# Last index picks on VectorE, three value blocks without row steps, and a normalisation spread over the last eight blocks

**Profile.** One profiled execution on the slowest core, in us unless ns is written; L12 is line 12 of the kernel. 1 busy time (PEld: TensorE's weight loads), 2 busy tenths in 40 slices (PEclk: granted clock), 3 DMA queues, 4 the chain that ended last, 5 costly groups with the idle time before them and its releaser, 6 DMA issues.

```text
span 4080.6 us, 62627 instructions
## 1 busy us (share of the span) xinstructions
PE 3864.0 (95%) x24143; PEld 3738.7 (92%) x24143; DVE 2592.7 (64%) x3356; ACT 1325.4 (32%) x1620; POOL 801.8 (20%) x514
## 2 busy tenths in 40 slices
PE   8988988979988988999999999999999999999996
PEld 6788987979965988999899999999999999999996
DVE  3423223352264336668888667777898889889895
ACT  3343212131253113232355422222333333333333
POOL 0000020020000002017600012222433333344430
PEclk9989988989999999999999999999999999999998
DMA  6541322213453222234455699999999999999993
GB/s 222 206 121 52 95 59 66 75 48 93 150 210 93 81 74 53 82 107 146 133 187 186 243 381 393 401 396 380 396 403 409 390 397 403 380 399 398 399 385 132
DMA packets 419889, 941.42 MB, mean 231 GB/s; under 512 B 27428, under 2 KB 300512, under 8 KB 367640
## 3 DMA queue, kind: packets, MB, share of 16 engines
q1 hardware_dynamic: 368160, 565.79, 40.4%
q0 software_dynamic: 51616, 374.19, 22.7%
HBM read 865.84 MB, written 72.77 MB: 230 GB/s over the span
## 4 chain that ended last, share of the span: by engine, by line
PE 74%; DVE 12%; DMA 8%; ACT 3%; issue 2%; DVEq 1%; POOL 0%; SPq 0%; ACTq 0%; POOLq 0%
PE pp L197 25%; PE pp L1133 23%; PE pp L1180 6%; DMA p_f<-p_scr 5%; PE pt L1180 3%; PE pl L1180 3%; DVE gbuf L1945 3%; PE pt L1107 2%; PE pp L808 2%; DVE v_lo L1968 2%; DVE xs_r L1949 1%; DMA u_raw<-in_peer_ut 1%; DVE p_lo L1972 1%; PE pt L808 1%; PE pp L875 1%
## 5 line engine op out<-in xcount | busy, mean ns | idle before, releaser
L1133 PE MATMUL pp<-h_hi,ut_hi 128*128 128x384 f32 x2048 | 704.1, 344 | 1.4 <-DVE ut_lo L1851 1.4
L1133 PE MATMUL pp<-h_lo,ut_hi 128*128 128x384 f32 x2048 | 690.8, 337 | 0.0
L1133 PE MATMUL pp<-h_hi,ut_lo 128*128 128x384 f32 x2048 | 689.0, 336 | 0.0
L212 DVE TENSOR_TENSOR w_lo<-raw,w_hi 128x2048 fp32r<-128x2048 f32 x120 | 274.8, 2291 | 426.4 <-ACT w_hi L207 426.4
L1509 ACT ACTIVATE v_hi<-v_raw 128x1024 fp32r<-128x1024 f32 x256 | 272.0, 1062 | 696.7 <-PE pp L1180 393.1
L1851 DVE TENSOR_TENSOR ut_lo<-u_raw,ut_hi 128x1024 fp32r<-128x1024 f32 x256 | 333.4, 1305 | 248.3 <-ACT ut_hi L1478 169.2
L1968 DVE TENSOR_TENSOR v_lo<-v_raw,v_hi 128x1024 fp32r<-128x1024 f32 x256 | 313.2, 1223 | 133.7 <-ACT v_hi L1509 133.7
L1133 PEld LDWEIGHTS pp<-h_hi,ut_hi 128*128 128x128 f32 x2048 | 385.9, 188 | 2.1 <-DVE ut_lo L1851 1.7
L1133 PEld LDWEIGHTS pp<-h_lo,ut_hi 128*128 128x128 f32 x2048 | 385.8, 188 | 0.0
L1133 PEld LDWEIGHTS pp<-h_hi,ut_lo 128*128 128x128 f32 x2048 | 385.1, 188 | 0.0
L207 ACT ACTIVATE w_hi<-raw 128x2048 fp32r<-128x2048 f32 x120 | 229.3, 1911 | 421.3 <-PE pp L197 299.3
(11 more groups left out here) (385 smaller groups left out, 7869.1 us busy)
## 6 DMA issues: line engine op xcount, KB each, us to landing
u_raw<-in_peer_ut SPq DMA_DIRECT2D x256, 512.0 KB, 5.9
v_raw<-in_peer_v SPq DMA_DIRECT2D x256, 512.0 KB, 7.8
p_f<-p_scr SPq DMA_DIRECT2D x256, 192.0 KB, 10.3
raw<-in_w_in SPq DMA_DIRECT2D x24, 1024.0 KB, 5.6
g_scr<-gs POOLq DMA_DIRECT2D x6, 4096.0 KB, 13.3
raw<-in_w_mk SPq DMA_DIRECT2D x16, 1024.0 KB, 4.8
raw<-in_w_mv SPq DMA_DIRECT2D x16, 1024.0 KB, 4.8
raw<-in_w_out SPq DMA_DIRECT2D x16, 1024.0 KB, 6.1
```

Source lines behind the costliest of these rows:

```text
L212: nc.vector.tensor_tensor(w_lo[:, s], raw[:, s], w_hi[:, s].bitcast(F32), ALU.subtract).then_inc(lo_ready, 1)
L1133: last = mm(pp[0][:, d, 0:N], w[:, d, k, :], x[:, k, S:S + N], start=(k == 0 and w is ut_hi and x is h_hi), stop=(k == KC - 1 and w is ut_lo))
```

**Old kernel.**

| what | value |
|---|---|
| median of 3 runs | 4071.61 us |
| the profiled execution's own time | 4082.29 us |
| its span | 4080.6 us |
| TensorE busy | 3864.0 us, 95% |
| VectorE busy | 2592.7 us, 64% of the span; 9 tenths in most slices of the value blocks |
| ScalarE, GpSimd busy | 32%, 20% |
| one split of `v` and one of `p` on VectorE (L1968, L1972) | 1.22 us and 0.55 us |
| one row step (L1949) | 2.35 us, x128 |
| last product of the value blocks | starts at 4039.81 us |
| mean DMA share and rate, 3600 to 3700 us | 1.01, 401 GB/s |

**Task.**

```python
def block(xb):
    q = (xb @ peer_wq).reshape(PEER_BLOCK, PEER_HEADS, 2, PEER_HALF)
    s = jnp.einsum('thpd,pkd->thpk', q, peer_subkeys)
    sv, si = lax.top_k(s, PEER_TOPK)
    cand = (sv[:, :, 0, :, None] + sv[:, :, 1, None, :])          # 16 x 16 pairs
    cidx = (si[:, :, 0, :, None] * PEER_N_KEYS + si[:, :, 1, None, :])
    fv, fi = lax.top_k(cand, PEER_TOPK)                            # over the 256 pairs
    eidx = jnp.take_along_axis(cidx, fi, axis=-1)
    gate = jax.nn.softmax(fv, axis=-1)
    act = jax.nn.gelu(jnp.einsum('thkd,td->thk', peer_u[eidx], xb))
    return jnp.einsum('thk,thkd->td', gate * act, peer_v[eidx])
h = layer_norm(ALPHA * h + peer_ffn(h, ...), ln3_g, ln3_b)
```

**Patch.** Three edits. The picks of the last of the eight heads move from GpSimd to VectorE, between the softmax's subtraction and its sum. In value blocks 128, 129 and 130 VectorE takes no row step; later blocks take one step, and every fourth at most two, until the planned count is reached again. The work on row tiles 0 and 1, which stood behind the last block, is cut into pieces that stand behind the splits of blocks 248 to 255 on VectorE and ScalarE; only the last output of tile 1 stays behind, and it now follows the last eight `add_out`.

```diff
@@ ScalarE
-            with act.Fori(1, NK // 4) as i:
+            with act.Fori(1, NK // 4 - 2) as i:
                 values(1, i)
...
-            act.wait_ge(step_done, NSTEP)
-            row_sum(0, [(xr, 0, D)])
-            row_square(0, xr)
-            row_std(0, P)
-            act.wait_ge(folded, 3)
-            row_sum(1, [(xs_r[0:NS], 0, D)])
-            row_square(1, xs_r[0:NS])
+            for n in range(8):
+                v_split(1, NK // 4 - 2 + n // 4, n % 4)
+                p_split(1, NK // 4 - 2 + n // 4, n % 4)
+                if n == 0:
+                    act.wait_ge(step_done, NSTEP)
+                    row_sum(0, [(xr, 0, D)])
+                elif n == 1:
+                    row_square(0, xr)
+                elif n == 2:
+                    row_std(0, P)
+                elif n == 4:
+                    act.wait_ge(folded, 3)
+                    row_sum(1, [(xs_r[0:NS], 0, D)])
+                elif n == 5:
+                    row_square(1, xs_r[0:NS])
             row_std(1, NS)
@@ VectorE, picks
             tt(gw4, gw4, sums[:, 0, :]..., ALU.subtract).then_inc(g_sub, 1)
+            eq4 = eq[:, :, :, :, :].rearrange("p x t k y -> p (x t) k y")
+            tt(eq4, eq4, sif[:, PH - 1].rearrange("p x t (k y) -> p (x t) k y", k=1).to_broadcast([P, 2 * NT1, TOPK, TOPK]),
+               ALU.mult)
+            for w in (8, 4, 2):
+                dve.drain()
+                tt(eq4[:, :, :, 0:w], eq4[:, :, :, 0:w], eq4[:, :, :, w:2 * w], ALU.add)
+            dve.drain()
+            tt(ij[:, :, :, (PH - 1) * TOPK:PH * TOPK].rearrange("p x t k -> p (x t) k"),
+               eq4[:, :, :, 0:1].rearrange("p n k y -> p n (k y)"), eq4[:, :, :, 1:2].rearrange("p n k y -> p n (k y)"), ALU.add)
             dve.wait_ge(g_exp, 1)
...
             next_rows(4, 2 * (PICK + 1))
-            dve.wait_ge(pool_step, PICK_STEPS * PH)
             dve.wait_ge(xr_done, 8)
@@ VectorE, value blocks
+            def sparse_tail(n):
+                if n == 0:
+                    mean_of(0, P, 1)
+                    add_fold(1)
+                elif n == 1:
+                    add_fold(2)
+                elif n == 2:
+                    var_of(0, P)
+                    add_fold(3)
+                elif n == 3:
+                    row_gain(0, P, xr, by_chunk(row_g[:, :]))
+                elif n == 4:
+                    row_bias(0, P, xr, by_chunk(row_b[:, :]))
+                elif n == 5:
+                    mean_of(1, NS, 1)
+                elif n == 6:
+                    var_of(1, NS)
+
+            def steps_of(m):
+                left = min(NSTEP, base + (m + 1) * (NSTEP - base) // STEP_M) - done[0]
+                return 0 if NK <= m < NK + 3 else max(0, min(left, 1 + (m % 4 == 2)))
             for m in range(2, 2 * NK):
                 if m == NK + 3:
                     for c in range(8):
...
-                while done[0] < min(NSTEP, base + (m + 1) * (NSTEP - base) // STEP_M):
+                for _ in range(steps_of(m)):
                     step()
+                sparse_tail(m - 2 * NK + 8)
...
-            mean_of(0, P, 1)
-            for k in range(1, 4):
-                ...
-            var_of(0, P)
-            row_out(0, P, xr, by_chunk(row_g[:, :]), by_chunk(row_b[:, :]))
-            mean_of(1, NS, 1)
-            var_of(1, NS)
-            row_out(1, NS, xs_r[0:NS], by_chunk(row_g[0:NS, :]), by_chunk(row_b[0:NS, :]))
             for c in range(8, KC):
                 add_out(c)
+            row_out(1, NS, xs_r[0:NS], by_chunk(row_g[0:NS, :]), by_chunk(row_b[0:NS, :]))
             mean_of(2, P, 2)
@@ GpSimd
                 if h >= 1:
                     picks(h - 1)
-            picks(PH - 1)
```

More of the change, by code:

```diff
@@ L2001, in _, with mean_of, var_of, row_gain @@
             base = done[0]
+            def mean_of(t, n, parts):
+                dve.wait_ge(ln_act, ACT_LN[f"sum{t}"])
+                x = rst[0:n, t]
+                for k in range(1, parts):
+                    tt(x[:, 0:1], x[:, 0:1], x[:, k:k + 1], ALU.add)
+                    dve.drain()
+                ts(x[:, 3:4], x[:, 0:1], -1.0 / D, None, ALU.mult).then_inc(ln_dve, 1)
+            def var_of(t, n):
+                dve.wait_ge(ln_act, ACT_LN[f"sq{t}"])
+                ts(rst[0:n, t, 5:6], rst[0:n, t, 4:5], 1.0 / D, EPS, ALU.mult, ALU.add).then_inc(ln_dve, 1)
+            def row_gain(t, n, x, gain):
+                dve.wait_ge(ln_act, ACT_LN[f"std{t}"])
+                nc.vector.reciprocal(rst[0:n, t, 6:7], rst[0:n, t, 5:6])
+                dve.wait_ge(tail_in, 80)
+                stt(x, x, rst[0:n, t, 3:4], gain, ALU.add, ALU.mult)
+            def row_bias(t, n, x, bias):
+                dve.drain()
+                stt(x, x, rst[0:n, t, 6:7], bias, ALU.mult, ALU.add).then_inc(row_ready, 1)
+            def row_out(t, n, x, gain, bias):
+                row_gain(t, n, x, gain)
+                row_bias(t, n, x, bias)
+            def by_chunk(x):
+                return x.rearrange("p (c n) -> p c n", n=P)
+            def add_fold(k):
+                dve.wait_ge(tail_in, 80)
+                if k >= 2:
+                    dve.wait_ge(folded, k - 1)
+                tt(xs_r[0:NS], xs_r[0:NS], by_chunk(fold[k][0:NS, :]), ALU.add).then_inc(folded, 1)
+            def sparse_tail(n):
[18 more added lines that the diff above has]
+                return 0 if NK <= m < NK + 3 else max(0, min(left, 1 + (m % 4 == 2)))
             for m in range(2, 2 * NK):
@@ L2177, in _ @@
                     picks(h - 1)
-            picks(PH - 1)
-            assert steps[0] == PICK_STEPS * PH
+            assert steps[0] == PICK_STEPS * (PH - 1)
             g.memset(alpha_s[:, :], 0.0).then_inc(iota_ready, 1)
```

**Estimate beforehand.** TensorE was taken to bound the kernel from expert scores to last value block; gains 2.3 + 9.9 + 10.9 = 23.1 us, less 1 us for steps caught up later, gave 4049.5 us, range 4042 to 4059.

**After the run.** Run time stayed within half a per cent, down by 0.37%.

The changed kernel takes 4060.04 us (median of 20 runs, 4054.09 to 4066.63); the kernel before takes 4074.95 us (20 runs, 4067.11 to 4084.08). The ratio is 0.9963, 95% interval 0.9956 to 0.9970: the kernel is 15.1 us faster, between 12.2 and 17.9 us.

A forecast was written before the change was run, and what follows sets the result against it.

The forecast's parts named there:

- The tail: Last transposes: stop falls from 10.2 to about 0.8 us, 16 transposes run at full clock; gain 9.4 + 1.5 us.
- The picks: Last head's picks cost VectorE 5.5 us, neighbours shorten; index ready near 2014.9 instead of 2017.2; gain 2.3 us.
- The middle: Middle value blocks: three 2.35 us steps leave the queue, 7.9 us stop goes whole, plus 2 us half clock; gain 9.9 us.
- the bad case: Second-half blocks of two steps, gathers at 400 GB/s, hold splits back; TensorE stands over 25 us, giving 4085 us; slower: 0.02.
- the catch-up: Later value blocks: three steps caught up in blocks with two steps on a 90% busy VectorE; 1 us taken off.

**Why the forecast had the direction right and the size wrong.**

The forecast was 4049.5 us, with a range of 4042 to 4059 us; the measured 4060.04 us lies 1 us above the range, and the gain is 15.1 us where 22.1 us were forecast.

**The main cause of what was measured.** The kernel is 15.1 us faster chiefly because the normalisation of the gathered rows no longer stands between the last value block and the last transposes: that edit alone gives 11.8 us (ratio 0.9971, 6.9 to 16.3 us), with TensorE's stop there down from 10.2 to 0.6 us. Taking three row steps out of the middle gives 4.1 us alone (ratio 0.9990, 0.4 to 7.7 us), and the picks on VectorE give at most a few (ratio 0.9997, interval across 1; 2.6 us less waiting in the trace). The three add up to 17.1 us, which agrees with the 15.1 us within their intervals, though these are wide.

**The tail: right.** It was forecast at 10.9 us: a stop of 0.8 us instead of 10.2, and faster transposes because TensorE, without a stop, stays at its full clock. The stop is 0.6 us and the first 16 transposes take 1.97 us instead of 3.68. From the last value product to the end it is 29.4 us instead of 40.8, so 11.4 us in the trace. The last outputs of the sample rows did fit into VectorE's wait for the first tile's sum, as forecast.

**The picks: right in the trace, too small for the timed runs.** The forecast was 2.3 us, by 5.5 us for the last head's picks on VectorE against a subtraction beside GpSimd that gets 5 us shorter and two splits of 2.4 us behind it. The picks took 6.2 us; the subtraction got 5.4 us shorter (6.19 to 0.82 us), the two splits 1.8 us (4.19 to 2.35 us), the multiply 0.4 us, and 1.4 us of waiting went. So the index is ready 2.8 us sooner after the comparison, and TensorE waits 6.5 us for it instead of 9.1.

**The middle: wrong, and this is the term that failed.** The forecast took the 7.9 us stop of the one profile of before, blamed it on the three row steps of 2.35 us in front of the eight additions, let it go whole, and added 2 us for the half clock behind it: 9.9 us, or 8.9 with the 1 us taken off for catching the steps up. Alone this edit gave 4.1 us (0.4 to 7.7). The runs show two errors in that.

- The size was that of one execution. With the steps still in place the same stop was 6.1 us in the kernel with only the tail changed and 3.3 us in the kernel with only the picks changed. The stretch of value blocks took 1086.5, 1083.3 and 1082.4 us in these three, and 1081.4, 1076.9 and 1082.9 us in the three profiles without the steps: on average 1084.1 against 1080.4, 3.7 us. That is near the 4.1 us of the timed runs, but the two groups overlap.
- The stop was not the steps' alone. Before, VectorE itself waits for `v_hi` in this stretch, because ScalarE waits 5.29 and 4.38 us for the loads of `p` in front of it, and the steps fill only part of that time. VectorE before, from the split of block 128 to the first addition:

```profile
3489.40 1.23 DVE L1968 TENSOR_TENSOR v_lo<-v_raw,v_hi 128x1024 fp32r<-128x1024 f32 x1 [4.29 <-ACT v_hi L1509]
3490.55 0.56 DVE L1972 TENSOR_TENSOR p_lo<-p_f,p_hi 128x384 fp32r<-128x384 f32 x1
3491.01 2.35 DVE L1949 SCALAR_TENSOR_TENSOR xr<-gbuf,wr,xr 128x2048 f32<-128x2048 f32 x1
3495.26 1.23 DVE L1968 TENSOR_TENSOR v_lo<-v_raw,v_hi 128x1024 fp32r<-128x1024 f32 x1 [1.89 <-ACT v_hi L1509]
...
3503.00 1.01 DVE L1976 SCALAR_TENSOR_TENSOR r<-r,pt 128x384 f32<-128x384 f32 x2
```

Two lengths make up the stop: the lead, from the start of the split of block 128 to the moment TensorE has ended block 127, and the stretch from the same start to the first addition. TensorE starts 0.7 us after the first addition does, so the stop is the stretch plus 0.7 us less the lead (us, from one profile each):

| kernel | lead | stretch | stop |
|---|---|---|---|
| before | 6.4 | 13.6 | 7.9 |
| only the tail changed | 7.0 | 12.4 | 6.1 |
| only the picks changed | 10.4 | 13.1 | 3.3 |
| changed | 6.5 | 9.7 | 3.8 |
| before, half the gathers left out | 11.3 | 12.2 | 1.6 |

Taking 7 us of steps out made the stretch only 3.2 us shorter (13.0 us on average in the first three rows; 9.7 us in the changed kernel and 10.0 with only the steps changed), as VectorE then waits for `v_hi` instead: 4.7 us within the stretch in the changed kernel, 1.9 before. The lead hangs on the loads. With about half the gathers left out and every step kept it is 11.3 us, and the stop is 1.6 us instead of 7.9; with the steps gone too there is none. So late loads without the steps left a stop of 3.8 us or none, and the steps with early loads left 1.6 us; the forecast priced the stop as if the steps made all of its 7.9 us. Why the lead differs between executions with the same work ahead of it (6.4 to 10.4 us) is not shown.

"DMA: Bandwidth & Descriptors" in the Trainium skill, section "Where 436 GB/s comes from", gives about 358 GB/s as the memory's limit for one core and 435 GB/s for the fabric. This kernel moved 399 GB/s over 300 us on one core at a DMA share of 1.01, above the first figure and below the second, so here the measurement decides. From 3400 to 3500 us the changed kernel's loads of `p` took 11.5 us from issue to landing (median), and 6.3 us with about half the gathers left out, where 280 GB/s were moved from 3600 to 3900 us and TensorE's stops in the value blocks were gone.

**The warning that was too weak.** The forecast took off 1 us for blocks with two steps and set the bad case there. With the steps edit alone those blocks cost 0.3 us of waiting, and in the changed kernel with the eight additions one block earlier a wait of 2.1 us for `p_lo` lies in their stretch. The bad case of 4085 us also does not follow from its words: it lies 35.5 us above the forecast, and they speak of more than 25 us. The danger of a full DMA was seen but put behind the middle, in the catch-up, and not at the middle itself, where the rows ahead of VectorE's additions already showed waits of 4.29 and 1.89 us for `v_hi`.

**The base.** The forecast subtracted from 4071.61 us, a median of three; the median of 20 is 4074.95 us. So 3.3 us of the miss of 10.5 us is the base. The middle, with its catch-up, is 4.8 us (8.9 forecast, 4.1 measured alone) and the picks are 1.1 us (2.3 against 1.2), while the tail gave 0.9 us more than forecast (11.8 against 10.9). What is left, 2.2 us, is what the three edits measured alone have over the three together, within the uncertainty of the runs.

What stays open: how much of the picks' 2.6 us reaches the end of the run, and whether the additions one block earlier are worth anything. The runs do not separate either from nothing.

**What to carry to other kernels.**

A stop in one profile is one draw: before it is put into a sum at full size, ask whether what ends it depends on loads under a full DMA, and if so expect it to differ between executions. Where an in-order engine has urgent work behind work that waits for a load, removing other work from its queue wins only the part that the load did not cover; look at what that engine itself waited for in the rows just ahead of the stop. Work that waits for nothing from the critical engine, such as a normalisation of rows that were finished blocks earlier, belongs in the gaps ahead of the end: here that was the safe part of the gain, and it came out as its rows said.

**What the runs showed of the hardware that was not expected.**

- The middle stop varied from 3.3 to 7.9 us between three executions whose kernels have the same order of work in the value blocks ahead of it, while the stop at the tail, which hangs on no load, was 10.2 us in each of the four profiles that have it.
- With about half the gathers left out, both kernels dropped by over 16 us (the ratio to before is 0.9960 for before and went from 0.9963 to 0.9922 for the changed kernel), although in the value blocks of before TensorE's listed waits went down by only 11.4 us (the middle stop from 7.9 to 1.6, and the four for `p_lo` at the first blocks from 5.1 to none). Part of the rest is the half clock behind the stops: behind the stop of 3.8 us in the changed kernel TensorE still ran at about half clock (0.62 and 0.52):

```profile
3495.00:3497.00 2.00, 2.00 (x8) 2.00 (x9) 2.00 (x5) 0.00 (x0) 0.00 (x0) 0.62 0.90 290
3497.00:3499.00 2.00, 2.00 (x8) 2.00 (x7) 2.00 (x4) 0.00 (x0) 0.00 (x0) 0.52 0.36 132
```

  So a stop of half the length did not halve the time at half clock (about 4 us behind both, before and changed). Behind the stop of 1.6 us, before with fewer gathers, the clock stayed at 1.00, and at the tail, where the stop went to 0.6 us, the transposes ran at full speed from the first on.
- A VectorE subtraction of 640 elements a partition took 6.19 us beside a GpSimd multiply and 0.82 us without it; two splits of 1024 elements took 4.19 us beside GpSimd's additions and 2.35 us without them.
